# Re-timed side work in the two mixer stages of a two-block kernel

### What does this kernel compute?

```python
for l in range(DEPTH):                       # 2 layers
    z = rms_norm_2(x, norm1_g[l]) @ w_in[l]
    (cq, ckv, kpe, gq, gk, gv, glr, gr, su, gates) = split_in(z)
    o_a = mla_mixer(cq, ckv, kpe, ...)       # 8 heads, softmax attention
    o_b = gla_mixer(gq, gk, gv, glr, gr, ...)
    o_c = s5_mixer(su, ...)                  # scan, GELU, gated linear unit
    g = sigmoid(gates + gate_b[l]).reshape(B, L, 3, D)
    merged = g[:,:,0]*(o_a @ w_br_mla[l]) + g[:,:,1]*(o_b @ w_br_gla[l]) + g[:,:,2]*(o_c @ w_br_s5[l])
    x = x + merged @ w_out[l]
    h2 = rms_norm_2(x, norm2_g[l])
    x = x + square(relu(h2 @ w_ff1[l])) @ w_ff2[l]
```

### What does the change do?

In the mixer stages four more units in each (33, 36, 39 and 42) get their low half from GpSimd. `gla`, `heads0`, `heads1` and `cutm` take most of their steps one to four units earlier. In `s5`, TensorE does the last part of the kernel matmuls after the second inputs instead of before, VectorE does `turn(0)` before `kernel_`, and the copies of the second half's output (`out(2)` and `out(3)`: four copies each) go from VectorE to ScalarE. In the heads' VectorE program a wait on VectorE's own last step is gone, and one scratch tile of `kernel_` lies elsewhere.

```diff
             x.pool = x.split and (STAGES[x.stage][0] is stage_b and u < 44 and x.i % 4 == 3
-                                  or STAGES[x.stage][0] is stage_c and 15 <= u < 27 and u % 3 == 0)
+                                  or STAGES[x.stage][0] is stage_c and 15 <= u < 45 and u % 3 == 0)
 C_TICKS = {
-    "gla": [12, 16, 17, 19, 20, 22, 23, 24, 25, 26, 27, 28],
+    "gla": [12, 16, 17, 18, 19, 21, 22, 23, 24, 25, 26, 27],
     "norms": [8, 9, 10, 11],
     "key": [25, 27],
-    "heads0": [30, 32, 34, 36, 39, 41, 44, 46, 48, 50, 53, 55],
-    "heads1": [31, 33, 35, 37, 40, 42, 45, 47, 49, 51, 54, 56],
-    "cutm": [58],
+    "heads0": [30, 31, 34, 35, 38, 40, 42, 43, 46, 48, 50, 51],
+    "heads1": [32, 33, 36, 37, 39, 41, 43, 44, 47, 49, 51, 52],
+    "cutm": [55],
# s5, TensorE
                 kernel_(range(8, 12))
                 yield
-                kernel_(range(12, 16))
-                yield
                 p.wait_ge(L.V("turned", l, 0), L.A("bt", l, 1, 1), L.V("u", l, 3))
                 inputs(1, range(0, 4))
                 yield
                 inputs(1, range(4, 8))
+                yield
+                kernel_(range(12, 16))
                 yield
# s5, ScalarE
                 yield
                 yield
-                yield
+                out(1, 2, L.b[0])
+                yield
+                out(1, 3, L.b[0])
                 yield
                 yield
                 tanh(0)
# heads, VectorE
-                    p.wait_ge(ev_scalar("pe", l, 0, 4 + 2 * l), L.V.now())
+                    p.wait_ge(ev_scalar("pe", l, 0, 4 + 2 * l))
# s5, VectorE
-                    own = v2(trig_flat[96:128, :], 16)
+                    own = v2(scr[96:128, 4, :], 16)
-                def out(r):
-                    p.wait_ge(L.P("y5", l, 1))
-                    for j in range(4):
-                        dst = SU[32 * r:32 * r + 32, :, :].rearrange("p c (k j) -> p c k j", j=4)[:, :, :, j]
-                        ins = e.tensor_copy(dst, v2(L.b[0][32 * j:32 * j + 32, 256 * (r % 2):256 * (r % 2) + 256], 4))
-                    ins.then_inc(V.inc("y5", l, r), 1)
-
                 def gelu(cp):
-                    p.wait_ge(L.A("y5", l, 0), V("y5", l, 3))
+                    p.wait_ge(L.A("y5", l, 0), L.A("y5", l, 1))
                 scans(0)
                 yield
+                yield
+                turn(0)
+                yield
                 kernel_()
                 yield
-                turn(0)
-                yield
-                yield
                 back_turn(1)
...
-                for i in range(7):
-                    yield
-                out(2)
-                yield
-                out(3)
-                yield
+                for i in range(9):
+                    yield
                 gelu(0)
```

More of the change, by code:

```diff
@@ L2255, in s5 @@
                 yield
-                kernel_()
                 yield
@@ L2259, in s5 @@
                 yield
+                kernel_()
                 yield
```

### What did one profiled run look like?

One profiled execution on the slowest core, in us unless ns is written; L12 is line 12 of the kernel. 1 busy time (PEld: TensorE's weight loads), 2 busy tenths in 40 slices (PEclk: granted clock), 3 DMA queues, 4 the chain that ended last, 5 costly groups with the idle time before them and its releaser, 6 DMA issues.

```text
span 2299.9 us, 42415 instructions
## 1 busy us (share of the span) xinstructions
PE 2178.9 (95%) x17464; PEld 2084.1 (91%) x17464; DVE 1657.4 (72%) x2992; ACT 1409.2 (61%) x2199; POOL 182.6 (8%) x170
## 2 busy tenths in 40 slices
PE   2989999999999899999999899899999999999999
PEld 2978899999999798999999898799999998899999
DVE  5898778578769987686779775746688584656653
ACT  2677887366545788874665455864554556764542
POOL 0000000022100000000223110000030110000000
PEclk9999999999999999999999999999999999999999
DMA  7545546557755554675565431445565422444664
GB/s 277 193 160 180 182 169 225 193 192 235 235 192 196 172 168 157 202 229 176 172 189 167 148 103 62 160 146 180 175 187 177 134 95 89 140 162 139 195 191 129
DMA packets 110593, 395.26 MB, mean 172 GB/s; under 512 B 12320, under 2 KB 13888, under 8 KB 110272
## 3 DMA queue, kind: packets, MB, share of 16 engines
q1 hardware_dynamic: 96768, 344.09, 46.0%
q0 software_dynamic: 11904, 43.03, 5.7%
q10 hardware_dynamic: 1728, 5.43, 0.6%
HBM read 391.46 MB, written 1.05 MB: 171 GB/s over the span
## 4 chain that ended last, share of the span: by engine, by line
PE 71%; ACT 12%; DVE 12%; issue 3%; DMA 1%; POOL 0%; SPq 0%; DVEq 0%; ACTq 0%
PE bank L552 70%; ACT scr L1057 3%; ACT WH L1057 3%; DVE WL L1582 3%; ACT L1046 3%; ACT arena L1057 2%; DVE arena L1646 2%; DMA ring<-in_w 1%; DVE arena L2308 1%; DVE scr L1629 1%; DVE scr L1831 1%; DVE scr L1818 1%; DVE small L1830 0%; PE bank L820 0%; PE bank L632 0%
## 5 line engine op out<-in xcount | busy, mean ns | idle before, releaser
L1057 ACT ACTIVATE WH<-ring 128x1024 fp32r<-128x1024 f32 (+1 forms) x638 | 669.5, 1052 | 707.9 <-PE bank L552 685.4
L552 PE MATMUL bank<-HTH,WH 128*128 128x256 f32 (+1 forms) x3408 | 975.8, 286 | 15.3 <-DVE HTL L1619 5.1
L552 PE MATMUL bank<-HTL,WH 128*128 128x256 f32 (+1 forms) x3408 | 961.9, 282 | 0.0
L552 PE MATMUL bank<-HTH,WL 128*128 128x256 f32 (+1 forms) x3408 | 961.2, 282 | 0.0
L1582 DVE TENSOR_TENSOR WL<-ring,WH 128x1024 fp32r<-128x1024 f32 (+2 forms) x610 | 744.3, 1232 | 194.3 <-ACT WH L1057 191.9
L552 PEld LDWEIGHTS bank<-HTH,WH 128*128 128x128 f32 (+1 forms) x3408 | 645.9, 190 | 27.4 <-issue 25.2
L552 PEld LDWEIGHTS bank<-HTL,WH 128*128 128x128 f32 (+1 forms) x3408 | 645.7, 189 | 2.5 <-issue 2.1
L552 PEld LDWEIGHTS bank<-HTH,WL 128*128 128x128 f32 (+1 forms) x3408 | 645.8, 189 | 0.1
L1046 ACT ACT_TABLE_LOAD x120 | 154.0, 1283 | 33.5 <-PE bank L552 16.1
L552 PE MATMUL bank<-ff2h,WH 128*128 128x256 f32 x512 | 144.0, 281 | 0.0
L552 PE MATMUL bank<-ff2l,WH 128*128 128x256 f32 x512 | 143.8, 281 | 0.0
(11 more groups left out here) (324 smaller groups left out, 3616.3 us busy)
## 6 DMA issues: line engine op xcount, KB each, us to landing
ring<-in_w SPq DMA_DIRECT2D x620, 512.0 KB, 4.1
arena<-in_wada POOLq DMA_DIRECT2D x80, 512.0 KB, 4.8
ring<-in_w SPq DMA_DIRECT2D x24, 384.0 KB, 3.6
arena<-in_wada SPq DMA_DIRECT2D x8, 512.0 KB, 19.1
arena<-in_wada ACTq DMA_DIRECT2D x8, 512.0 KB, 21.7
XT<-in_xt SPq DMA_DIRECT2D x1, 1024.0 KB, 8.9
arena<-in_s POOLq DMA_DIRECT2D x4, 256.0 KB, 3.6
ring<-in_w SPq DMA_DIRECT2D x8, 128.0 KB, 2.0
```

The costliest lines, as they stand in the source:

```text
L552: ins = e.matmul(out, a, b, start=(start and i == 0), stop=(stop and i == len(pairs) - 1))
L1057: return e.activation(out, a, func, **kw)
```

### How fast was the old version?

| | value |
|---|---|
| median of three runs | 2297.02 us (2292.72 to 2301.67) |
| the profiled execution: its own time | 2301.67 us |
| the profiled execution: span, mean granted clock | 2299.9 us, 0.987 |
| TensorE matmul busy | 2178.9 us (95%) |
| VectorE busy | 1657.4 us (72%) |
| ScalarE busy | 1409.2 us (61%) |
| GpSimd busy | 182.6 us (8%) |
| chain that ended last, by engine | PE 71%, ACT 12%, DVE 12%, issue 3%, DMA 1% |

### Did it help?

Slower: a run takes 1.2% more time than it did.

The changed kernel took 2323.27 us (median of four runs, 2319.38 to 2327.50), the kernel before, beside it, 2295.01 us: a ratio of 1.0118, 95% interval 1.0090 to 1.0148. It is slower by 27 us. The profiled execution has a span of 2323.7 us, and the granted clock, averaged over it, is 0.985.

A forecast was written before the change was run, and what follows sets the result against it. TensorE was taken to bound the kernel, with ScalarE the limit in the mixer stages after the native units. Per stage 5.5 us recovered less 1.4 and 2.6 gave 1.5, 3 us over both: 2294 us, range 2281 to 2304 us.

The forecast's parts named there:

- three units of lead hide that: Mixer stages: four low halves moved to GpSimd, 2.7 us each, stay hidden, except for the first unit after the native ones.
- the 1.4 us that the forecast set down for the first unit after the native ones: Each mixer stage: GpSimd's low half of that unit is not hidden and may add about 1.4 us.
- takes out late ScalarE waits: Mixer stages: heads running up to four units earlier remove late ScalarE waits; no separate size given.
- the sum built on it: Per mixer stage: 5.5 us recovered, less 1.4 and 2.6 us, gives 1.5 us gained; 3 us over both.
- the three waits that it named: TensorE, first mixer stage: 7.8 us behind ScalarE's evictions, 2.9 behind VectorE's merge at L1715, 1.0 behind a VectorE low half.
- the two more table loads of 1.28 us: Each mixer stage, ScalarE's saturated stretch: first pair's exponentials on both sides of a tanh eviction cost 2.6 us.
- the term of 5.5 us recovered: Each mixer stage: about 5.5 us of the 12 us of TensorE waits within the change's reach are recovered.
- The stages that bound the change: The change acts only in the second block's two mixer stages, with about 12 us of reachable waits each, 24 us in all.
- ScalarE as the full engine there: Mixer stages after the short native units: ScalarE becomes the limit, busy 51.1 us of the 55 us from 1435 us.
- The eight copies moved to ScalarE: Mixer stages: copies of 0.62 us each leave VectorE and go to ScalarE where it has room.
- The way in which it would end slower: Longer full ScalarE stretch and merge waiting for both heads: 2.6 + 2.9 us a stage, 11 us, 2308 us; over 0.5% slower: 0.10.

### Why was the prediction wrong?

The forecast was a small gain, 2294 us, within a range of 2281 to 2304 us. The change cost 27 us instead (2323.27 us against 2295.01 us, 1.18%).

**The main cause** is the new timing of the head steps in each mixer stage, together with GpSimd's low halves, which collide with one of those steps. With the head steps alone put back, the kernel was 0.46% over the kernel before (2309.36 us), so some 16 of the 27 us came back; with only the four low halves of a stage put back, 0.62% (2313.70 us), so some 13 us; the new head steps by themselves made the kernel before 0.43%, some 10 us, slower (2306.27 us). (The kernel before took 2297.90 us beside these runs.) The two savings overlap. Where in a stage the time is lost is read from when ScalarE starts the high half of each unit, later than in the kernel before. With the old head steps, the low halves on GpSimd cost nothing between units 37 and 48 of a stage, where the changed kernel loses about 10 us; with the new ones they cost half of that.

**How the low halves cost time: the step "three units of lead hide that" failed.** The forecast had GpSimd's longer low half hidden by the three units between ScalarE's high half and its use. The lead did hide the length of GpSimd's instruction: in the whole execution no instruction waited for one, so the 1.4 us that the forecast set down for the first unit after the native ones did not show. What it did not hide is the collision with a small copy on VectorE, on which TensorE waited. Timeline of VectorE, changed kernel, first mixer stage (start, length, instruction, idle time before it and its releaser):

```profile
1472.01 1.22 DVE L1584 TENSOR_TENSOR WL<-ring,WH 128x1024 fp32r<-128x1024 f32 x1
1473.26 2.45 DVE L2029 COPY scr<-arena 32x512 f32<-32x512 f32 x1
1475.73 0.69 DVE L2234 SCALAR_TENSOR_TENSOR arena<-scr,arena 128x512 f32<-128x512 f32 x1
```

The timelines of GpSimd and of TensorE at the same moment:

```profile
1472.25 3.17 POOL L2383 TENSOR_TENSOR WL<-ring,WH 128x1024 fp32r<-128x1024 f32 x1 [12.20 <-ACT WH L1057]
```

```profile
1475.85 1.19 PE L552 MATMUL bank<-scr,cst 96*128 96x512 f32 x1 [4.30 <-DVE scr L2029]
```

The copy of 32x512 words took 2.45 us, and 2.46 us at the same place of the second mixer stage; all eight such copies of the kernel before took 0.42 us each. It began while GpSimd's low half of unit 39 ran, and ended 0.3 us after it (1473.26 + 2.45 = 1475.71, 1472.25 + 3.17 = 1475.42). The chain of work that ended last runs through this copy with its whole 2.45 us. The low half on GpSimd was itself longer: 3.17 us here, while the other six in this stage took 2.37 to 2.85 us, and it began while VectorE's own low half ran. The copy belongs to a head step that the new table puts one unit later, at unit 36 instead of 35; at its old place it took 0.42 us although GpSimd did the low half. The Trainium skill, page "SBUF — State Buffer", section "Who interferes with whom", says that a VectorE copy in its two-port mode and a GpSimd instruction exclude each other, and that whoever issues first holds the shared ports for the whole instruction. The trace agrees, with 2.45 us beside 0.42 us and an end just behind GpSimd's; in which mode the copy ran it does not show.

TensorE stood still for 4.3 us, and in that time the clock fell. Windows of the changed kernel (length, busy time of TensorE, its weight load, VectorE, ScalarE, GpSimd; then PEclk, DMA share, GB/s):

```profile
1463.00:1471.50 8.50, 8.50 (x61) 7.29 (x59) 3.42 (x6) 8.41 (x13) 0.00 (x0) 1.00 0.21 66
1471.50:1475.80 4.30, 0.05 (x1) 0.00 (x0) 4.24 (x4) 4.27 (x6) 3.17 (x1) 0.75 0.30 97
1475.80:1479.30 3.50, 3.45 (x5) 1.51 (x5) 1.29 (x2) 0.51 (x2) 0.00 (x0) 0.50 0.56 180
1479.30:1483.00 3.70, 3.70 (x28) 3.60 (x27) 0.11 (x1) 3.33 (x5) 0.00 (x0) 0.84 0.00 0
```

The granted clock is 0.50, the lower of the two levels (1.2 GHz), for the 3.5 us after that wait. TensorE, which was at 1.00 before, makes the sums of the last head pair at half speed, and ScalarE, which needs them, waits in its turn:

```profile
1479.63 1.28 ACT L1046 ACT_TABLE_LOAD   x1 [3.32 <-PE bank L552]
```

This line is of ScalarE's timeline: 3.32 us idle until TensorE was done, in the stretch that ScalarE sets. With the four low halves back on VectorE the same place reads:

```profile
1471.00:1472.90 1.90, 0.20 (x2) 0.00 (x1) 1.84 (x4) 1.90 (x4) 0.00 (x0) 1.00 0.00 0
1472.90:1476.40 3.50, 3.47 (x19) 2.54 (x20) 2.40 (x3) 3.45 (x5) 0.00 (x0) 1.00 0.75 171
```

TensorE idles for 1.7 us instead of 4.3, the clock does not fall, and 19 matmuls run in 3.5 us instead of 5. With only the low half of unit 39 put back on VectorE, the loss between units 37 and 48 halved just as well (5.4 and 5.3 us), but the whole kernel gained only 2 us, which is within the noise (2321.42 us); another small copy collided there (2.43 us), and it ran more of its time at the lower clock elsewhere, for which the reason is open. So the collision is shown as the cause in the stretch; that it is all that the low halves cost over the whole kernel is not shown.

**How the head steps cost time: the step "takes out late ScalarE waits" and the sum built on it failed.** The prediction counted TensorE's waits in the first mixer stage and took 5.5 of 12 us as recovered. Two of the three waits that it named did shrink (evictions 7.8 to 4.3 us, VectorE's merge 2.9 us to none); the third, behind a low half, grew from 1.0 to 3.7 us. Together they fell from 11.7 to 8.0 us, so 3.7 us were recovered. But steps of the heads that depend on each other now stand closer together, and new waits came to light: those of TensorE behind ScalarE's work for the heads, of which the list of the kernel before has none, are 8.0 us in four waits. With the head steps put back they are 1.8 us. Moving only the softmax steps of the heads in the kernel before gave the same loss of 5.4 us between units 37 and 48. Of the 5.6 us that ScalarE took longer there from the high half of unit 42 to that of unit 46, the two more table loads of 1.28 us that the forecast had in its sum are 2.6 us, and a new wait for TensorE is 1.9 us. So the loads were priced rightly; what failed is the term of 5.5 us recovered, against which new waits of more than its size stood.

**A term was left out: the order of the S5 work.** The change puts VectorE's work on the S5 kernel (`kernel_`) behind `turn(0)`, and the prediction gave no price to that. ScalarE needs its result for the shifted copies. ScalarE's timeline, changed kernel:

```profile
1372.27 0.58 ACT L1057 ACTIVATE arena<-bank 128x512 f32<-128x512 f32 x1
1375.90 2.55 ACT L1057 ACTIVATE arena<-arena 32x512 f32<-32x512 f32 x4 [3.05 <-DVE arena L2187]
```

It waits 3.05 us for the last instruction of that work (L2187), and the next high half starts 3.0 us late in both stages. With the old order alone put back this delay was gone. That kernel took 2318.14 us, 0.88% over the kernel before instead of 1.18%, and as the intervals of the two overlap, the share of the order in the whole time is not shown. With the head steps put back 0.46% were left, the S5 order among it. The rest was not taken apart: the earlier GLA steps and the copies on ScalarE were not put back alone, and TensorE's wait behind a VectorE step of GLA grew from 0.7 to 2.2 us in the first stage.

**What held.** The stages that bound the change, ScalarE as the full engine there, and the two table loads. The eight copies moved to ScalarE are not seen as a loss: from unit 22 to unit 33, where they run, the lag of the changed kernel shrinks (6.0 to 3.8 us in the first stage).

**The way in which it would end slower** was priced at 11 us: the table loads and a longer wait at the merge. The table loads came, the wait behind the merge vanished, and the collision, the lower clock and the S5 order were not in that price.

### What carries over to other kernels?

Waits that a trace lists are only those that are left under the present schedule: bringing dependent steps closer together can make new ones, as the 8.0 us here, so price a re-timing by the round trip of each step (who must answer before the next may start), not by the old waits that it removes. Before work goes to GpSimd, look at what VectorE does in the same microseconds: here a 0.42 us copy that another engine waited for ended only with the GpSimd instruction beside it. And a gap on TensorE can cost more than itself, as here, where 3.5 us at half the clock followed one of 4.3 us.

### What did the hardware show that was not expected?

- A VectorE copy of 32x512 words, 0.42 us by itself, took 2.45 us beside a GpSimd subtraction of 128x1024 words; that subtraction took 3.17 us, where the other six of the stage took 2.37 to 2.85 us.
- TensorE's granted clock was 0.50 for 3.5 us after a standstill of 4.3 us, and stayed at 1.00 after one of 1.7 us at the same place. At another place of the kernel before it was 0.50 for 3.4 us close behind a wait of 1.8 us (at 1391.5 us).
